# Blocks 2 and 3 of a hybrid decoder layer mixed and queried together, among block 1's experts

**Trace summary.** How to read it: one execution, slowest core, us unless ns; L and a number is a source line. 1 busy time by engine, 2 the same in 40 slices (tenths; PEclk the granted TensorE clock), 3 DMA queues, 4 the chain that set the end, 5 groups by cost and what they waited for, 6 DMA issues and landing times.

```text
span 1620.7 us, 12649 instructions
## 1 busy us (share of the span) xinstructions
PE 1339.7 (83%) x3680; PEld 649.8 (40%) x3680; DVE 1090.3 (67%) x2437; ACT 662.2 (41%) x1693; POOL 610.6 (38%) x529
## 2 busy tenths in 40 slices
PE   8999999688867799879777798898677787888775
PEld 3445554344333345434333344443333333333332
DVE  0223788767877777767767777677778766677754
ACT  0341333764333466533333386633333433333322
POOL 0000433334445344443444344443344443444441
PEclk9999999989988999999889999999898999999999
DMA  8454899999999999999999999999999999999994
GB/s 277 177 172 181 345 412 386 375 353 416 410 411 416 415 420 420 421 415 412 407 415 401 407 407 382 390 415 413 407 416 416 411 416 417 417 422 418 421 418 205
DMA packets 127253, 618.02 MB, mean 381 GB/s; under 512 B 11840, under 2 KB 45648, under 8 KB 61520
## 3 DMA queue, kind: packets, MB, share of 16 engines
q0 software_dynamic: 73728, 536.90, 80.7%
q1 hardware_dynamic: 53456, 80.31, 14.1%
HBM read 615.08 MB, written 2.10 MB: 381 GB/s over the span
## 4 chain that ended last, share of the span: by engine, by line
PE 43%; DMA 38%; ACT 8%; DVE 6%; issue 3%; POOL 1%; SPq 0%; DVEq 0%; POOLq 0%; ACTq 0%
DMA ring<-in_experts_dram,idx 36%; PE bank L809 23%; PE bank L585 4%; PE bank L778 4%; DVE ring L1270 3%; PE bank L616 3%; PE bank L582 2%; PE bank L752 2%; DMA wst<-in_w_query_dram 2%; ACT small L1034 2%; POOL ring L560 1%; ACT L1030 1%; ACT diag L1040 1%; PE bank L690 1%; ACT L925 1%
## 5 line engine op out<-in xcount | busy, mean ns | idle before, releaser
L809 PE MATMUL bank<-ring,diag 128*128 128x512 f32 x1740 | 871.4, 646 | 255.7 <-ACT diag L1040 244.5
L560 POOL DMA_INDIRECT ring<-in_experts_dram,idx x512 | 607.7, 1187 | 979.9 <-PE bank L809 689.5
L809 PEld LDWEIGHTS bank<-ring,diag 128*128 128x128 f32 x1740 | 339.5, 204 | 706.3 <-ACT diag L1040 347.2
L1270 DVE CUSTOM_DVE_ANT_0 ring<-ring,linear_sb 128x1024 f32<-128x1024 f32 x256 | 311.5, 1222 | 202.9 <-DMA ring<-in_experts_dram,idx 202.2
L1270 DVE CUSTOM_DVE_ANT_0 ring<-ring,x_first 128x1024 f32<-128x1024 f32 x256 | 309.2, 1222 | 128.5 <-DMA ring<-in_experts_dram,idx 127.6
L1030 ACT ACTIVATE small<-small 128x2 f32<-128x2 f32 x256 | 51.9, 203 | 604.2 <-DVE small L1270 603.3
L1040 ACT ACTIVATE diag<-ident,small 128x128 f32<-128x128 f32 x435 | 155.1, 395 | 8.4
L1034 ACT ACTIVATE small<-small 128x1 f32<-128x1 f32 x512 | 122.8, 287 | 8.4
L778 PE MATMUL bank<-wst,x1T 128*128 128x256 f32 x512 | 117.8, 384 | 2.9 <-DMA wst<-in_w_query_dram 2.9
L778 PEld LDWEIGHTS bank<-wst,x1T 128*128 128x128 f32 x512 | 98.2, 192 | 29.1 <-issue 16.8
L1283 DVE SCALAR_TENSOR_TENSOR acc<-ring,small,acc 128x1024 f32<-128x1024 f32 x77 | 98.4, 1278 | 15.3 <-ACT small L1034 12.4
(11 more groups left out here) (170 smaller groups left out, 1019.5 us busy)
## 6 DMA issues: line engine op xcount, KB each, us to landing
wst<-in_w_query_dram SPq DMA_DIRECT2D x32, 1024.0 KB, 25.3
wst<-in_w_out_dram SPq DMA_DIRECT2D x16, 1024.0 KB, 11.2
ring<-in_w_in_dram SPq DMA_DIRECT2D x4, 2048.0 KB, 10.4
ring<-in_experts_dram,idx POOLq DMA_INDIRECT x512, 12.7
wst<-in_w_in_dram SPq DMA_DIRECT2D x6, 1024.0 KB, 13.1
ring<-in_xT_dram SPq DMA_DIRECT2D x4, 512.0 KB, 7.0
wst<-in_w_in_dram SPq DMA_DIRECT2D x4, 512.0 KB, 7.7
wst<-in_w_in_dram SPq DMA_DIRECT2D x1, 2048.0 KB, 9.3
```

The lines of the kernel that those rows point to most:

```text
L560: g.indirect_dma_start(rows[s], None, experts, bass.IndirectOffsetOnAxis(ap=idx[:, col:col + 1], axis=0)).then_inc(landed[s], 16)
L809: mm = t.matmul(bank[n][:], diag[:, s, :], rows[s][:, D + n * 512:D + (n + 1) * 512], start=VALS[m] == (VALS[b * SLOTS - 1] if b else 0) + ...
L1270: ins = v.tensor_tensor_reduce(u, u, x_sb[b % 2], 1.0, 0.0, ALU.mult, ALU.add, dots[:, s:s + 1])
```

**Timings so far.**

| what | before |
|---|---|
| median of 3 runs | 1620.71 us (1619.13 to 1624.13) |
| the profiled execution's own time | 1622.63 us |
| its span in the trace | 1620.7 us |
| mean granted clock of TensorE | 0.943 of full speed |
| busy: PE, DVE, ACT, POOL | 1339.7, 1090.3, 662.2, 610.6 us |
| bytes moved by DMA | 618.02 MB, mean 381 GB/s |
| of them the gathers of experts | 536.90 MB |
| chain that ended last, by engine | PE 43%, DMA 38%, ACT 8%, DVE 6% |

**Reference program.**

```python
def layer(x):                                   # x: (512, 1024)
    proj = x @ w_in                             # columns of two head groups
    o_gla = rms_norm(gla_mixer(...)) * silu(g)  # 4 heads, gated linear attention
    o_sb = rms_norm(stick_breaking(q, k, v))    # 8 heads of 64, strictly causal, blocks of 128 queries
    x = layer_norm(ALPHA * x + concat([o_gla, o_sb]) @ w_out)     # w_out: 1024 x 1024
    qry = x @ w_query                           # w_query: 1024 x 2048, 8 heads of 2 x 128
    scores = einsum(qry, sub_keys)              # 2 x 128 scores for each head and token
    # top 16 of each half, top 16 of the 256 sums: 16 experts a head, 128 a token
    ffn = sum over the 128 experts of gate * gelu(expert_u[e] . x) * expert_v[e]
    return layer_norm(ALPHA * x + ffn)
```

**Modification.** Stick-breaking, mixing and norm of blocks 2 and 3 are both laid among block 1's experts. One pass of pieces of w_out serves both blocks, and one pass of w_query: each piece is multiplied with both blocks' activations, queries and scores of the two stand side by side in one bank, and block 3's scores are kept in a part of SBUF until its routing. Block 3's residual stream and its transposed form get places of their own. ADDED of block 1 becomes that of blocks 0 and 2, the sums of a stick tile are planned one tick earlier, and the steps of routing are planned on shared ticks (STEP_AT) rather than one a tick.

```diff
-ADDED = {0: (1, 5), 1: (3,), 2: (1, 5), 3: ()}
...
 TURN_BANK = {0: 6, 1: 7, 2: 7, 3: 7}
-MIX_BANKS = {0: (2, 3), 1: (3, 4), 2: (3, 4), 3: (3, 4)}
-X1T_BANKS = {0: (4, 5), 1: (5, 7), 2: (5, 7), 3: (5, 7)}
+MIX_BANKS = {0: (2, 3), 1: (3, 4), 2: (3, 4), 3: (5, 6)}
+X1T_BANKS = {0: (4, 5), 1: (5, 7), 2: (3, 7), 3: (5, 6)}
...
 QUERY_LEAD = 16
+X_BUF, X_USE = (0, 1, 0, 2), (1, 1, 2, 1)
+MADE_WITH = {0: (0,), 1: (1,), 2: (2, 3)}
+STEP_AT = {"query": 0, "copy_q": 1, "query_T": 1, "copy_qT": 2, "scores": 2, "copy_scores": 3, "top_1": 4, "top_2": 5,
+           "best": 6, "gate_exp": 6, "pick": 7, "routed": 8}
 X1T_AT = 45
 PASS_2_AT, LINEAR_AT, TURN_AT, STICK_1_AT = 1, 1, 20, 20
...
-def stick(b, t):
+def stick(blocks, t):
 
     out, z_at, log_at, sum_at, w_at, av_at = [], {}, {}, {}, {}, {}
-    tiles = [n for n, tile in enumerate(SB_TILES) if tile[0] == b]
+    tiles = [n for n, tile in enumerate(SB_TILES) if tile[0] in blocks]
     for i, n in enumerate(tiles):
-        _, par, c = SB_TILES[n]
+        b, par, c = SB_TILES[n]
         z_at[n] = t + i if i < ZB else w_at[n - ZB] + 1
         if i and z_at[n] <= z_at[n - 1]:
             z_at[n] = z_at[n - 1] + 1
         log_at[n] = z_at[n] + 1
         if i >= SP_BUFS:
-            log_at[n] = max(log_at[n], sum_at[TILE1[b, SB_TILES[n - SP_BUFS][1]]] + 1)
-        sum_at[n] = max([log_at[n] + 2] + [log_at[m] + 2 for m in range(TILE0[b, par], n)])
+            log_at[n] = max(log_at[n], sum_at[TILE1[SB_TILES[n - SP_BUFS][:2]]] + 1)
+        sum_at[n] = max([log_at[n] + 1] + [log_at[m] + 1 for m in range(TILE0[b, par], n)])
         w_at[n] = sum_at[n] + 1
         if i >= W_BUFS:
-            w_at[n] = max(w_at[n], av_at[SB_TILES[n - W_BUFS][1]] + 1)
+            w_at[n] = max(w_at[n], av_at[SB_TILES[n - W_BUFS][:2]] + 1)
         if c == 0:
-            av_at[par] = w_at[n] + 1
+            av_at[b, par] = w_at[n] + 1
         out += [(z_at[n], ("z", n)), (log_at[n], ("log", n)), (log_at[n] + 1, ("sp", n)), (sum_at[n], ("sums", n)), (w_at[n], ("w", n))]
-    out += [(av_at[par], ("av", (b, par))) for par in range(2)]
-    return out, av_at[1] + 1
-
-
-def finish(b, t):
-
-    out = [(t, ("copy_sb", b)), (t, ("mix", (b, 0))), (t + 1, ("squares", (b, 1))), (t + 1, ("mix", (b, 1))),
-           (t + 1, ("roots", (b, 1))), (t + 2, ("gate", (b, 1))), (t + 2, ("turn", (b, 1))),
-           (t + 3, ("copy_oT", (b, 1))), (t + 4, ("mix", (b, 2))), (t + 5, ("mix", (b, 3))),
-           (t + 6, ("residual", b)), (t + 6, ("variance", b)), (t + 6, ("root", b)), (t + 7, ("normalise", b))]
-    return out, t + 8
+    out += [(at, ("av", arg)) for arg, at in av_at.items()]
+    return out, {b: av_at[b, 1] + 1 for b in blocks}
+
+
+def turned_rows(b, t):
+
+    return [(t, ("copy_sb", b)), (t + 1, ("squares", (b, 1))), (t + 1, ("roots", (b, 1))), (t + 2, ("gate", (b, 1))),
+            (t + 2, ("turn", (b, 1))), (t + 3, ("copy_oT", (b, 1)))]
+
+
+def finish(blocks, ts):
+
+    out = []
+    for b in blocks:
+        out += turned_rows(b, ts[b])
+    t, n = ts[blocks[-1]], len(blocks)
+    out += [(t, ("mix", (blocks[0], 0))), (t + n, ("mix", (blocks[0], 1))), (t + 1 + n + n // 2, ("mix", (blocks[0], 2))),
+            (t + 1 + 2 * n + n // 2, ("mix", (blocks[0], 3)))]
+    t += 2 + 2 * n + n // 2
+    for b in blocks:
+        out += [(t, ("residual", b)), (t, ("variance", b)), (t, ("root", b)), (t + 1, ("normalise", b))]
+        t += 1
+    return out, t + 1
...
-    if b < NB - 1:
+    if b < 2:
         if b == 0:
+            blocks = (1,)
             more, t = linear()
             more = second_pass() + more + [(t, ("load_late", 0))]
             t = STICK_1_AT
         else:
-            more, t = [(1, ("load_x", b + 1))], 2
+            blocks = (2, 3)
+            more, t = [(1, ("load_x", 2)), (1, ("load_x", 3))], 2
         pairs += more
-        more, t1 = stick(b + 1, t)
-        last, t2 = finish(b + 1, t1)
-        stretch = (X1T_AT - 2 - t) / (t2 - t)
-        assert stretch >= 1 or (b == 0 and t2 <= X1T_AT), (b, t2)
-        stretch = max(stretch, 1)
+        more, ts = stick(blocks, t)
+        last, t2 = finish(blocks, ts)
+        stretch = max((X1T_AT - 2 - t) / (t2 - t), 1)
+        assert t2 <= X1T_AT, (b, t2)
         pairs += [(t + int((at - t) * stretch), step) for at, step in sorted(more + last, key=lambda pair: pair[0])]
-        pairs += [(X1T_AT, ("turn_x1", b + 1)), (X1T_AT + 1, ("copy_x1T", b + 1))]
+        for i, m in enumerate(blocks):
+            pairs += [(X1T_AT + i, ("turn_x1", m)), (X1T_AT + 1 + i, ("copy_x1T", m))]
     heads = [(b, h) for h in range(1, PH)] + [(b + 1, 0)] * (b < NB - 1)
     for r, head in enumerate(heads):
-        for i, step in enumerate(ROUTE):
-            pairs.append((8 * (r + 1) - QUERY_LEAD + i, (step, head)))
+        for step in ROUTE:
+            if head[0] in MADE_WITH or STEP_AT[step] > STEP_AT["copy_scores"]:
+                pairs.append((8 * (r + 1) - QUERY_LEAD + STEP_AT[step], (step, head)))
...
-        x_sb = [x_first[:], linear_sb[:, 0:1024]]
+        osT_of = [osT[:], osT[:], osT[:], ogT[:, 0]]
+        x_sb = [x_first[:], linear_sb[:, 0:1024], x_first[:], linear_sb[:, 5120:6144]]
         ln2 = linear_sb[:, 1024:3072].rearrange("p (a d) -> p a d", a=2)
...
+        x1T_of = [x1T[:], x1T[:], x1T[:], stick_sb[:, 0:1024].rearrange("p (k t) -> p k t", k=KC)]
+        held = stick_sb[:, 1024:3072].rearrange("p (h s n) -> p h s n", h=PH, s=2)
+        q_both = [rt[:, 0:256], rt[:, 0:256], stick_sb[:, 3072:3584]]
+        qT_both = [rt[:, 256:512], rt[:, 256:512], stick_sb[:, 3584:4096]]
         sc = rt[:, 512:768].rearrange("p (s n) -> p s n", s=2)
         sc2 = rt[:, 768:1024].rearrange("p (s n) -> p s n", s=2)
...
                 elif step == "load_x":
-                    sp_eng.wait_ge(dot_done, (arg - 1) * TICKS)
-                    sp_eng.wait_ge(acc_made, arg - 1)
-                    sp_eng.dma_start(x_sb[arg % 2], x_v[arg]).then_inc(x_in[arg % 2], 16)
+                    if arg == 2:
+                        sp_eng.wait_ge(dot_done, TICKS)
+                        sp_eng.wait_ge(acc_made, 1)
+                    else:
+                        sp_eng.wait_ge(turned, ORD["turn", (NB - 1, 0)])
+                    sp_eng.dma_start(x_sb[arg], x_v[arg]).then_inc(x_in[X_BUF[arg]], 16)
...
             def mix(b, q):
                 n = PIECE_AT["mix", (b, q)]
+                blocks = MADE_WITH[b]
                 if q == MIX_ORDER[b][0]:
                     if b:
-                        pe.wait_ge(w_exp, TILE1[b, 1] + 1)
+                        pe.wait_ge(w_exp, TILE1[blocks[-1], 1] + 1)
+                        pe.wait_ge(sb_copied, blocks[-1] + 1)
                     else:
                         pe.wait_ge(gla_copied, 2)
-                pe.wait_ge(oT_copied, ORD["copy_oT", (b, q // 2)])
+                pe.wait_ge(oT_copied, ORD["copy_oT", (blocks[-1], q // 2)])
                 pe.wait_ge(piece_in[n % WST], 16 * (n // WST + 1))
                 wo = piece[n % WST].rearrange("p (k n) -> p k n", k=2)
                 for k in range(2):
                     kk = (2 * q + k) % 4
-                    oT = ogT[:, max(b - 1, 0), kk, :] if q < 2 else osT[:, kk, :]
-                    for half in range(2):
-                        mm = t.matmul(bank[MIX_BANKS[b][half]][:], oT, wo[:, k, half * 512:(half + 1) * 512],
-                                      start=q == MIX_ORDER[b][0] and k == 0, stop=q == MIX_ORDER[b][3] and k == 1,
-                                      skip_group_check=True)
+                    for m in blocks:
+                        oT = ogT[:, max(m - 1, 0), kk, :] if q < 2 else osT_of[m][:, kk, :]
+                        for half in range(2):
+                            mm = t.matmul(bank[MIX_BANKS[m][half]][:], oT, wo[:, k, half * 512:(half + 1) * 512],
+                                          start=q == MIX_ORDER[b][0] and k == 0, stop=q == MIX_ORDER[b][3] and k == 1,
+                                          skip_group_check=True)
                 mm.then_inc(mixed, 1)
...
             def query(b, h):
                 n = PIECE_AT["query", (b, h)]
+                blocks = MADE_WITH[b]
                 if h == 0:
-                    pe.wait_ge(x1T_copied, b + 1)
+                    pe.wait_ge(x1T_copied, blocks[-1] + 1)
                     if b == 0:
                         pe.wait_ge(mix_used, 1)
-                if n >= 0 and (b or h):
+                if b or h:
                     pe.wait_ge(sc_copied, b * PH + h)
                 pe.wait_ge(piece_in[n % WST], 16 * (n // WST + 1))
                 wq = piece[n % WST].rearrange("p (k n) -> p k n", k=KC)
-                for k in range(KC):
-                    mm = t.matmul(bank[ROUTE_BANK][:, 0:QW], x1T[:, k, :], wq[:, k, :], start=k == 0, stop=k == KC - 1)
+                for i, m in enumerate(blocks):
+                    for k in range(KC):
```

(66 more changed lines are left out.)

**Forecast.** The DMA system was taken to bound the kernel, so bytes are time while the ring of gathered rows stays full. 1620.7 - 30 (bytes) - 7 (block 2) + 16 (block 1) = 1600 us, range 1587 to 1615.

**Outcome.** Run time went up by 0.89%.

The changed kernel takes 1635.44 us (median of 5 runs, 1631.46 to 1639.87) against 1620.71 (five runs beside it, 1616.56 to 1624.13): ratio 1.0089, 95% interval 1.0070 to 1.0108. It is slower by 14.7 us. The bytes did go: 605.43 MB are moved, 12.6 less, and yet the mean rate fell from 381 to 371 GB/s.

A forecast was written before the change was run, and what follows sets the result against it.

The forecast's parts named there:

- The bytes: Block 3's own pass over w_out and w_query goes: 12.6 MB at 415 GB/s, 30 us less if the gathers take all.
- The shorter routing steps change little: Routing steps planned on shorter, shared ticks: claimed to change little, with no time given in the sum.
- Block 2 without block 3's tiles: Block 2's experts lose eight stick-breaking tiles: rate 419 GB/s instead of 390 over some 100 us, 7 us back.
- Block 1 with fourteen tiles: Block 1's experts, some 43 ticks, about 240 us: ScalarE's tile work delays ring slots, 393 GB/s against 419, 16 us more.
- The additions moved to VectorE: Twelve additions move to VectorE: they take load off PE, and VectorE has room (66.93 of 90 us); no time given.
- The strongest way to the other side: Block 1 becomes a ScalarE and PE chain at 340 GB/s: 240 us become 296, end about 1640; slower by over 0.3%: 0.11.

**Why the prediction was wrong.**

The prediction was 1600 us: from the 1620.7 us before, 30 us less for the bytes, 7 us less for block 2 without block 3's stick-breaking tiles, 16 us more for block 1 with fourteen tiles. The measured time is 1635.44 us, slower than before and not faster.

**The main cause.** The change also plans the routing steps of a head on shared ticks. With them one a tick again, and all else as changed, the kernel took 1606.35 us: the shared ticks cost 29.1 us, twice the measured loss of 14.7 us. The step of the prediction that failed is "The shorter routing steps change little". I had read them as a matter of how early a head's indices are ready. What counts is that engines run their instructions in order. If a step and the step of another engine that it needs stand in one tick, the waiting engine stands still ahead of its share of that tick's experts. ScalarE stood 148.5 us ahead of the gates' exponential, against 13.5 before, and with the steps apart 15.2. Part of it only replaces the wait for the dots (452.8 us against 603.3); the rest delays the weighing behind it, PE's product behind that, and the release of the gather's ring slots. The diff and the order of work in the kernel would have shown it: VectorE's best 16 take 3.0 us (from 1030.25 to 1033.23 us in one tick of block 2), all of it between that tick's dots and their weighing.

It is not one pair of steps. With only the exponential moved a tick later the kernel took 1615.44 us. With every step on a tick of its own but the best 16 and the exponential, which still shared one, it took 1615.91, though the wait at the exponential stayed at 136.5 us. So either sharing alone costs some 9 us over the kernel with none (1606.35), and both together 29.1. In block 2 one alone costs nothing (333.7 us against 335.6 with none) and both 13.9; a ring of eight slots that can hide one delay and not two would do that, which is argued and not shown. Ahead of block 1's experts one alone costs 7.8 or 9.2 us and both 12.7. In block 3, where PE has only the experts, the loss is nil (338.8 against 338.5 us). In block 1, where PE has the most other work, it is 1.2 us (390.0 against 388.8), so PE's load does not tell by itself where such waits cost time; why they cost so little there stays open.

**The bytes: right.** I took 30 us for 12.6 MB at 415 GB/s. With those pieces not loaded in the kernel before, it was 27.3 us faster (1594.60 against 1621.90 us).

**Block 2 without block 3's tiles: right in kind, too small.** I took 7 us. With routing steps one a tick, block 2's experts take 335.6 us; with only the bytes gone, 346.3. That is 10.7 us, two single profiles compared, and block 3's mixing and norm left block 2 together with the tiles.

**The doubled queries: no term.** Each query matmul of block 2 now has one of block 3 behind it, among block 2's experts, and the prediction put that at nothing. With seven of eight of block 3's query matmuls left out the changed kernel took 1627.81 us, 7.6 us less, and block 2 was 9.4 us shorter. The 10.7 us above are what is left after this cost; how large it is with the routing steps apart was not tried.

**Block 1 with fourteen tiles: right in kind, half its size.** I took 16 us; block 1's experts grew by 30.6 us (359.4 to 390.0), and by 29.4 with the routing steps apart. The rate was 325 to 356 GB/s from 600 to 750 us, not the 393 that I estimated. ScalarE's functions and table loads for block 3's tiles are 13.8 us of it: without them block 1 took 376.2 us. I had stretched the work evenly over 43 ticks, but the plan puts fourteen tiles into ticks 2 to 29, often two in a tick. With PE's scores and tail sums of those tiles gone too block 1 took 373.4 us, 2.8 us less, which is no more than single profiles differ by. Some 14 us are left that no run settles. Block 2's own six tiles stand in ticks 2 to 14 of the changed plan and in 2 to 25 of that before, and the rate is low about there (360 GB/s from 600 to 650 us) even with block 3's tiles off both engines; that their spacing is the rest is argued, not shown. Block 3's mixing and norm, which moved to block 1 as well, are not it: they begin at 752 us, and from 750 us on the rate is 408 GB/s, where the last stretch of the block had 409 before (745 to 910 us).

The Trainium skill, "ScalarE: Activation LUTs", section "What ACT_TABLE_LOAD costs", gives about 1283 ns for a load, and the traces agree at 1283 ns; block 1 has 27 such loads for tiles, against 12 before. The same section of the Trainium skill adds a drain, which makes 2.66 us of a switch. The trace here differs: the load ahead of the weighing ran from 1033.69 us, 0.02 us after the instruction before it, and the function behind it began at 1034.98, so a switch costs 1.3 us.

**The additions moved to VectorE: right.** With them on PE again the kernel took 1643.30 us, 7.9 us more.

**The strongest way to the other side** was named as a chain through ScalarE and PE in block 1, 340 GB/s over 240 us, 1640 us. The number is near by luck: the crowd is real and lasts from 600 to 750 us, but it exists in the kernel with routing steps apart too, and that one takes 1606.35 us.

The sum in its parts, by what was measured: bytes -27.3, block 2 -10.7, block 1 +29.4, shared ticks +29.1, makes +20.5 where +14.7 was measured. Of the difference, the largest part lies ahead of block 1's experts, where the kernel with steps apart is 8.6 us quicker than before (542.4 against 551.0 us). What does it there wasn't isolated, and two kernels with one and the same plan up to there differ by 3.5 us (551.0 and 547.5). The plan of that stretch differs in two ways: the sums stand a tick earlier, and the norm and mixing of block 1 have moved by a tick or two. By this the third piece of mixing stands two ticks ahead of the copy that it needs, where it stood two ticks behind it. PE, which had no such wait before, waits there once, in the changed kernel

```profile
PE bank L781 <- ACT osT L1009: 6.5, 1, 6.5
```

and with routing steps one a tick

```profile
PE bank L780 <- ACT osT L1008: 3.2, 1, 3.2
```

It is one more step placed ahead of the result it needs, and no run moved it alone.

**What to carry to other kernels.**

Where engines follow one plan in order, a step that needs another engine's result belongs a slot after the one that makes it, above all ahead of the work that frees the buffers of a DMA-bound ring. Two waits can cost more together than the sum of each alone (29.1 us against 9.1 and 9.6, and in block 2 13.9 us against nothing), so a change of many steps is worth taking apart: here the large idea (12.6 MB less) brought 15.5 us and a small table of offsets took 29.1. And work that moves from one block to another is priced in the ticks where the plan puts it, not over the block.

**What the runs showed of the hardware.**

The granted clock of TensorE differed where its busy time did not. In block 3's experts, where the two kernels give PE the same work, the stretch from 1405 to 1465 us of the changed kernel reads

```profile
1405.00:1465.00 60.00, 43.05 (x89) 17.55 (x88) 44.28 (x112) 22.34 (x68) 25.94 (x23) 0.89 1.00 410
```

and the like stretch with routing steps one a tick

```profile
1397.00:1457.00 60.00, 44.78 (x99) 17.39 (x98) 41.73 (x96) 20.96 (x67) 24.14 (x24) 1.00 1.01 422
```

PE is busy for 43.05 and 44.78 us of 60. What differs is how it waits. With the steps one a tick none of its waits is longer than 1.49 us; in the changed kernel two are:

```profile
1416.53 19.35 PE L841 MATMUL bank<-ring,diag 128*128 128x512 f32 x40 [5.87 <-ACT diag L1073]
...
1456.64 8.63 PE L841 MATMUL bank<-ring,diag 128*128 128x512 f32 x15 [5.89 <-ACT diag L1073]
```

Each time the clock fell to its lower level, 1.2 of 2.4 GHz, during the wait and was still there when the matmuls began:

```profile
1413.00:1416.00 3.00, 0.00 (x0) 0.00 (x0) 2.97 (x8) 2.32 (x6) 0.00 (x0) 0.50 0.99 410
1416.00:1419.00 3.00, 2.47 (x3) 1.17 (x4) 2.86 (x7) 2.00 (x8) 0.00 (x0) 0.50 1.04 431
...
1454.00:1460.00 6.00, 3.36 (x4) 1.50 (x5) 5.04 (x12) 4.16 (x13) 0.00 (x0) 0.50 1.02 423
```

Over the whole span the clock was 0.92 against 0.952 of full speed. The Trainium skill, "TensorE: Matmul & The Clock Gate", section "What's actually happening", says that activity releases a throttle between 1.2 and 2.4 GHz; the trace agrees, with eight matmuls at 5.40 us behind a wait of 2.44 us, where the clock was 0.50 from 1028 to 1030 us, against 3.60 us at the full clock. So a wait of ScalarE can cost PE twice, in the wait and in the matmuls behind it. In block 3 neither shows in the length: 338.8 and 338.5 us.
